# Attention of a hybrid encoder layer in steps of both heads, with 256-query output tiles, a normalisation spread over two pairs and four Fourier table buffers

## The edit

Attention goes in *steps* instead of items: a step is a bank of scores of each of the pair's two heads, so 8 steps a pair (4 where d is 16). In `scores` the matmuls of the two heads alternate, chunk by chunk: rows 0 to 63, rows 64 to 127, and so on, each head into its own bank; four banks are for scores now, two for output. TensorE's order is scores of the next step, the dense tiles of this step, values of this step. ScalarE and VectorE do both heads of the next step one after the other (`exps`, `muls`) before they turn to what this step leaves them, and `PT` has two buffers of two heads.

An output bank now holds 256 queries of both heads. For dilations 1 and 4 these tiles are shifted by 64 queries (`pieces_of`), so that step i completes tile i; odd chunks fall into two pieces. `add_out` copies or adds both heads at once, in two instructions where a tile spans two residue classes.

Dense work comes in whole tiles (`dense_step`): one projection tile a step (two where d is 16), and two value tiles in the first two pairs. The projections run two tiles further ahead: the first two of pair 1 are done in `load_stage`, and the last two steps of a pair (the last step where d is 16) make the first two tiles of the pair after the next.

The normalisation of a triple lies in the next triple's first two pairs: the reciprocal in step 6 of the first, one product a step in the second. `rbc` is half as large, and the broadcast comes in four quarters, of which the third and fourth wait until the products of the first and second are done.

There are four Fourier table buffers (the second two lie where `qk` and `PT` were). Tables 2 and 3 no longer wait for matmuls, and in SyncE's queue they stand behind the reload of the denominators.

```diff
+def pieces_of(d, q0, w):
+
+    lead = 0 if d == 16 else 64
+    out = []
+    pos = q0
+    while pos < q0 + w:
+        t = (pos + lead) // 256
+        end = min(q0 + w, 256 * (t + 1) - lead)
+        out.append((t, pos + lead - 256 * t, pos, end - pos))
+        pos = end
+    return out
+
+
+def tiles_of(d, step):
+
+    if d == 16:
+        return (2 * step, 2 * step + 1)
+    return (7, 8) if step == 7 else (step,)
+
+
+def dense_step(k, i):
+
+    out = [("v", k + 1, c) for c in (2 * i, 2 * i + 1)] if k < 2 else []
+    per = 2 if PAIRS[k][1] == 2 else 1
+    for n in range(i * per, (i + 1) * per):
+        kk, m = (k + 1, n + 2) if n < 6 else (k + 2, n - 6)
+        if kk < 12:
+            out.append(("proj", kk, m // 4, m % 4))
     return out
...
-    PT = at("PT", 192704, BF16, [3, 512])
-    rd = at("rd", 195808, F32, [32])
-    rbc = at("rbc", 196448, F32, [2, S], parts=64)
+    PT = at("PT", 192704, BF16, [2, 2, 512])
+    rd = at("rd", 196800, F32, [32])
+    rbc = at("rbc", 196928, F32, [2, H], parts=64)
...
-    dftb = at("dftb", 137248, BF16, [2, 8, 512])
+    dftb = [at("dftb0", 137248, BF16, [2, 8, 512]), at("dftb1", 180064, BF16, [2, 8, 512])]
...
+    STEPS = [(k, i) for k in range(12) for i in range(4 if PAIRS[k][1] == 2 else 8)]
+    LAST_PV = (11, 3, 1)
...
+            def scores(k, i):
...
+                vs = [v for v in VIS[GROUPS[PAIRS[k][1]][1]] if v[3] == i]
+                bks = []
+                for e2 in range(2):
+                    key = (s, k, i, e2)
+                    bks.append(take(("score",) + key, (a_exp, key), sturn[0] % 4))
+                    sturn[0] += 1
+                for n, (c, q0, w, _, bcol) in enumerate(vs):
+                    for e2 in range(2):
+                        r = slice(64 * e2, 64 * e2 + 64)
+                        ins = pe.matmul(bks[e2][:, bcol:bcol + w], qk[r, k % 2, 1, c * 128:(c + 1) * 128],
+                                        qk[r, k % 2, 0, q0:q0 + w], start=n == 0, stop=False, skip_group_check=True)
+                        if n == len(vs) - 1:
+                            ins.then_inc(score.sem, score.tick((s, k, i, e2)))
...
-                for e2, bi in its[:2]:
-                    scores(e2, bi)
-                dense = dense_of(s, k)
-                for ii, it in enumerate(its):
-                    if ii + 2 < len(its):
-                        scores(*its[ii + 2])
-                    for _ in range(dense_rate(k)):
-                        next(dense, None)
-                    if ii > 0:
-                        values(*its[ii - 1], (FIRST[k] + ii - 1) % 3)
-                for _ in dense:
-                    pass
-                values(*its[-1], (FIRST[k] + len(its) - 1) % 3)
+                vs = [v for v in VIS[d] if v[3] == i]
+                for part in range(2 if d == 16 else 1):
+                    for e2 in range(2):
+                        if part == 0:
+                            pe.wait_ge(d_mul.sem, d_mul.at((s, k, i, e2)))
+                        for (c, q0, w, _, bcol) in (vs[2 * part:2 * part + 2] if d == 16 else vs):
+                            for t, col, pos, n in pieces_of(d, q0, w):
+                                first = (k, t) not in obank
+                                if first:
+                                    obank[k, t] = take(("o", s, k, t), (d_acc, (s, k, t)), 4 + oturn[0] % 2)
+                                    oturn[0] += 1
+                                ins = pe.matmul(obank[k, t][0:65, 256 * e2 + col:256 * e2 + col + n],
+                                                V[:, g, c, 2 * pp + e2, :],
+                                                PT[:, par, e2, bcol + pos - q0:bcol + pos - q0 + n],
+                                                start=first, stop=False, skip_group_check=True)
+                    ins.then_inc(pv.sem, pv.tick((s, k, i, part)))
+
+            scores(0, 0)
+            for n, (k, i) in enumerate(STEPS):
+                if n + 1 < len(STEPS):
+                    scores(*STEPS[n + 1])
+                for t in dense_step(k, i):
+                    for _ in (v_tile if t[0] == "v" else proj_tile)(s, *t[1:], b=6 + dturn[0] % 2):
+                        pass
+                    dturn[0] += 1
+                values(k, i, n % 2)
...
+            for tq in range(2):
+                for _ in proj_tile(s, 1, 0, tq):
+                    pass
...
+        def exps(s, n):
...
+            if n >= 2:
+                kp, ip = STEPS[n - 2]
+                act.wait_ge(pv.sem, pv.at((s, kp, ip, 1 if PAIRS[kp][1] == 2 else 0)))
...
+        def product(s, pp, n):
+
+            e2, q = n // 4, n // 2
+            cs = cs512(n % 4)
+            if n % 2 == 0:
+                dve.wait_ge(rden_in[q % 2].sem, rden_in[q % 2].at((s, pp, q)))
+            if n == 0:
+                dve.wait_ge(d_acc.sem, d_acc.at((s, 3 * pp + 2, 7)))
+            dve.tensor_tensor(out=attnT[64 * e2:64 * e2 + 64, pp, cs], in0=acc[pp % 2][0:64, e2, cs],
+                              in1=rbc[:, q % 2, 512 * (n % 2):512 * (n % 2) + 512],
+                              op=ALU.mult).then_inc(d_attn.sem, d_attn.tick((s, pp, n)))
...
+            muls(s, 0)
+            for n, (k, i) in enumerate(STEPS):
                 pp, g = PAIRS[k]
-                d = GROUPS[g][1]
...
+                if n + 1 < len(STEPS):
+                    muls(s, n + 1)
+                if g == 0 and pp > 0 and i == 6:
+                    reciprocals(s, pp - 1)
+                if g == 1 and pp > 0:
+                    product(s, pp - 1, i)
+                for t in tiles_of(GROUPS[g][1], i):
+                    add_out(s, k, t)
...
-            if n >= 2:
-                sp.wait_ge(f_mm.sem, f_mm.at((s, "pq"[n % 2], 0, 2 if n % 2 == 0 else 1)))
-            sp.dma_start(out=dftb[:, n % 2], in_=dft_d[n // 2, n % 2]).then_inc(
-                dft_in[n % 2].sem, dft_in[n % 2].tick((s, n), 16))
+            sp.dma_start(out=dftb[n // 2][:, n % 2], in_=dft_d[n // 2, n % 2]).then_inc(
+                dft_in[n].sem, dft_in[n].tick(s, 16))
...
+        def rdenominators(s, pp):
             sp.wait_ge(d_rec.sem, d_rec.at((s, pp)))
             sp.dma_start(out=rden_s.rearrange("o (p j) -> (o p) j", j=32), in_=rd).then_inc(
                 rden_out.sem, rden_out.tick((s, pp), 16))
             sp.wait_ge(rden_out.sem, rden_out.at((s, pp)))
-            if pp > 0:
-                sp.wait_ge(d_attn.sem, d_attn.at((s, pp - 1, 7)))
-            sp.dma_start(out=rbc.rearrange("p e t -> p (e t)"), in_=rden_s.to_broadcast([64, 2 * S])).then_inc(
-                rden_in.sem, rden_in.tick((s, pp), 16))
+            for q in range(4):
+                if q >= 2:
+                    sp.wait_ge(d_attn.sem, d_attn.at((s, pp, 2 * q - 3)))
+                elif pp > 0:
+                    sp.wait_ge(d_attn.sem, d_attn.at((s, pp - 1, 2 * q + 5)))
+                sp.dma_start(out=rbc[:, q % 2, :], in_=rden_s[:, q * H:(q + 1) * H].to_broadcast([64, H])).then_inc(
+                    rden_in[q % 2].sem, rden_in[q % 2].tick((s, pp, q), 16))
...
             for pp in range(3):
                 denominators(s, pp)
+                rdenominators(s, pp)
...
             denominators(s, 3)
             load_dft(s, 2)
             load_dft(s, 3)
+            rdenominators(s, 3)
```

233 lines of the change are left out of this document (84 added, 149 removed).

## What the kernel has to compute

```
proj = x @ w_in                      # q, k, v of 24 heads of 64; u_f (512); two gates (1024 each)
for g, (window, dilation) in enumerate(((128,1),(512,4),(2048,16))):     # 8 heads each
    # query i attends to keys i + m*dilation, |m| <= 64, with a T5 bias by distance
    out[g], lse[g] = dilated_window_attention(q_g, k_g, v_g, rel_bias_g)
attn   = sum_g softmax_g(lse)[g] * out[g]                                # 8 heads of 64
y      = sigmoid(gate_a) * (attn @ w_attn_out) \
       + sigmoid(gate_f) * (real(fft2(u_f)) @ w_fourier_out)
h      = layer_norm(alpha * x + y @ w_out)
out    = layer_norm(alpha * h + square(relu(h @ w_up + b_up)) @ w_down + b_down)
```

## Where the time went without the edit

| | us |
|---|---|
| median of three runs | 2483.66 (2480.3 to 2486.26) |
| profiled execution | 2486.26 |
| its span, slowest core (core 2) | 2484.6 |
| other cores' spans | 2460.1 to 2481.4 |
| PE busy in the span | 2221.4 (89%), granted clock 0.959 |
| DVE, ACT, POOL busy | 1074.1, 780.7, 171.3 |
| attention, first sequence (111.07 to 469.62) | 358.55 |
| attention, second sequence (1359.54 to 1684.87) | 325.33 |
| Fourier, first sequence, up to the merge's first output matmul (469.62 to 538.19) | 68.57 |

### Profiler output for the unedited kernel

The page is one execution under the profiler, slowest core; times in us unless marked ns, Lnnn a source line. Parts: engine busy times, 40 slices in busy tenths (PEclk is TensorE's granted clock), DMA queues, the critical chain, the costliest instruction groups (busy, mean ns, idle before and its releaser), DMA issues.

```text
span 2484.6 us, 33575 instructions; the slowest of 8 cores (2460.1 to 2484.6 us)
## 1 busy us (share of the span) xinstructions
PE 2221.4 (89%) x11166; PEld 1092.0 (44%) x11378; DVE 1074.1 (43%) x1928; ACT 780.7 (31%) x1434; POOL 171.3 (7%) x202
## 2 busy tenths in 40 slices
PE   2999887879979999999938999997999899999996
PEld 1554333524434444444424554444444344444443
DVE  0223554533454454545132246665344444444442
ACT  0544443312233232323013444542222422223220
POOL 0000000000000020202020000000000001011012
PEclk9999898889989999999969999998999899999998
DMA  9515445354324453535365011215212344544342
GB/s 190 113 26 68 70 69 86 81 127 76 58 85 165 141 178 129 188 122 180 120 142 142 9 18 35 44 27 137 69 26 68 110 153 146 176 140 166 135 155 101
DMA packets 51303, 265.41 MB, mean 107 GB/s; under 512 B 7794, under 2 KB 7922, under 8 KB 30716
## 3 DMA queue, kind: packets, MB, share of 16 engines
q1 hardware_dynamic: 37540, 207.16, 24.6%
q0 software_dynamic: 13600, 56.10, 14.3%
HBM read 302.27 MB, written 35.91 MB: 136 GB/s over the span
## 4 chain that ended last, share of the span: by engine, by line
PE 78%; DMA 13%; DVE 4%; issue 3%; ACT 1%; POOL 1%; SPq 0%; DVEq 0%; POOLq 0%; ACTq 0%
PE bank L520 17%; PE bank L507 17%; PE bank L291 11%; PE bank L441 9%; PE bank L279 7%; PE bank L452 5%; PE bank L462 4%; DMA xs<-x 3%; DMA den_s<-acc 3%; PE bank L333 3%; DMA rbc<-rden_s 2%; PE bank L350 2%; DMA rd<-den_s 1%; DMA rden_s<-rd 1%; PE bank L264 1%
## 5 line engine op out<-in xcount | busy, mean ns | idle before, releaser
L507 PE MATMUL bank<-h1T,wup 128*128 128x512 bf16 x2000 | 447.3, 381 | 14.8 <-ACT ah1T L679 8.6
L520 PE MATMUL bank<-hidT,wdn 128*128 128x512 bf16 x2016 | 446.0, 379 | 2.2 <-DMA wdn<-wdn_s 0.5
L291 PE MATMUL bank<-xT,wqk 128*128 128x512 bf16 x1482 | 377.8, 388 | 6.6 <-issue 4.5
L507 PEld LDWEIGHTS bank<-h1T,wup 128*128 128x128 bf16 x2048 | 200.7, 98 | 251.9 <-issue 19.6
L520 PEld LDWEIGHTS bank<-hidT,wdn 128*128 128x128 bf16 x2048 | 200.3, 98 | 241.1 <-issue 1.0
L703 ACT ACTIVATE hidT<-rr 128x512 bf16<-128x512 f32 x256 | 161.2, 630 | 359.8 <-DVE rr L955 359.0
L955 DVE TENSOR_SCALAR rr<-bank,pvec 128x512 f32<-128x512 f32 x256 | 189.6, 749 | 178.9 <-PE bank L507 174.3
L441 PE MATMUL bank<-xT,wg 128*128 128x512 bf16 x1000 | 230.5, 380 | 1.5 <-issue 0.3
L623 ACT ACTIVATE PT<-bank 128x448 bf16<-128x448 f32 (+1 forms) x320 | 177.6, 568 | 127.3 <-PE bank L350 102.9
L817 DVE TENSOR_TENSOR PT<-PT,tab 128x448 bf16<-128x448 bf16 (+1 forms) x320 | 129.3, 407 | 181.4 <-ACT PT L623 178.7
L291 PEld LDWEIGHTS bank<-xT,wqk 128*128 128x128 bf16 x1536 | 133.1, 99 | 164.9 <-issue 44.0
(11 more groups left out here) (95 smaller groups left out, 1744.8 us busy)
## 6 DMA issues: line engine op xcount, KB each, us to landing
wup<-wup_s SPq DMA_DIRECT2D x64, 1024.0 KB, 5.9
wdn<-wdn_s SPq DMA_DIRECT2D x64, 1024.0 KB, 4.8
xs<-x SPq DMA_DIRECT2D x32, 512.0 KB, 5.1
xr<-x SPq DMA_DIRECT2D x32, 512.0 KB, 4.2
out<-zn SPq DMA_DIRECT2D x32, 512.0 KB, 6.8
wqk<-wqk POOLq DMA_DIRECT2D x24, 512.0 KB, 7.7
wup_s<-wup POOLq DMA_DIRECT2D x8, 1024.0 KB, 15.0
rbc<-rden_s SPq DMA_DIRECT2D x8, 1024.0 KB, 7.4
```

Source lines behind the costliest of these rows:

```text
L291: ins = pe.matmul(bk[:, :], wqk[:, k % 2, which, dc, :], xT[:, dc, cs512(tq)], start=dc == 0, stop=dc == 7)
L507: ins = pe.matmul(bk[:, :], wup[:, n % 2, dc, j * 128:(j + 1) * 128], h1T[:, dc, :], start=dc == 0, stop=dc == 7)
L520: ins = pe.matmul(bk[:, :], wdn[:, n % 2, fc, :], hidT[:, fc, :], start=fc == 0, stop=fc == 31)
```

## Forecast, written ahead of the run

TensorE was taken to bound attention, with transfer stalls added in the first sequence. From 2486.3 us, attention terms -76.4, stalls -5 and Fourier -16 gave 2389, stated as 2388 us; own range 2368 to 2410, 2352 to 2432 with the next two cases.

## On the chip

Run time went down by 3.3%.

The changed kernel takes 2400.6 us (median of 2399.7 to 2401.2 in three undisturbed executions; times below are of such executions), the kernel before 2482.8 us beside it: a ratio of 0.9668, with an interval from 0.9649 to 0.9687. A second set of executions beside the experiments gave 2399.1 us and 0.9664 (0.9644 to 0.9683). So it is faster by 82 us, where the forecast's sum had 97 from the profiled execution (2486.3 to 2389). The time lies inside the range and 13 us above the point.

The account below looks back on a forecast made before the run.

Parts of the forecast that it names:

- Row halves: Attention scores: the two heads' matmuls on opposite row halves run side by side, halving their stream, -16.2 us per sequence.
- Visits: TensorE in attention: 80 instead of 160 visits to the scores, 0.22 us each, -17.4 us per sequence.
- Pair boundaries: TensorE's wait for the last projection tile, 0.9 us at 11 boundaries, mostly goes: -8.4 us per sequence.
- Small waits: Mid-stage attention: a third of TensorE's 9.4 us wait for mask products goes, -3 us per sequence, bounds 0 and 7.
- End of attention: After dense tiles run out VectorE sets the pace: 17 us against 10.8, a cost of 6 us per sequence.
- the two moved tiles: Two projection tiles, 3.5 us, leave attention and stand ahead of it: no gain, no loss overall.
- the narrower matmuls: Shifted output tiles cut odd chunks: 80 more value matmuls per sequence at 0.01 us each, a cost of 0.8 us.
- Stalls: First attention: transfer stalls move to the broadcast at two triples, 2 x 14 = 28 us against 33.2 lost before: -5.
- The rival in which small transfers pass the casts: First attention: small transfers pass the weight casts, so no stall, -28 us, 2360; chance 0.14 for no stall.
- Fourier stage: TensorE's 15.61 us table wait goes, normalisation is late next: -11 us in the first sequence, -5 in the second, together -16.
- fed by quarters they should end at about 515 instead of 520.4: Fourier stage: the last triple's normalisation products, fed by a broadcast in four quarters, end at that earlier time.
- the additions' wait for late tables: First Fourier stage: 5 us before the merge's first output matmul, taken as the second half of the additions waiting.

Follow-up runs that it names:

- Score blocks: Changed kernel with each step's score matmuls as all of head 0, then all of head 1, instead of alternating heads: 2409.3 us, 0.9689.

## Looking back

### Why the prediction was near, and where it failed

**Row halves: right.** The step's four matmuls take 0.30 us in the chain, 0.3 was forecast, the step 2.52 against 2.5, and opposite halves start 2 ns apart. What it is worth no run measures by itself, as the other order of the heads changed nothing. An estimate from the rows: two items to a step are 0.40 us; less one visit at 0.18 to 0.21, some 0.2 is left for the halves, where 0.19 was forecast.

**Visits: the price right, the count wrong.** 0.18 to 0.21 us against 0.22. But the forecast counted 160 visits, and in the order of TensorE's matmuls there are 130 up to the last dense tile: at each of eleven boundaries the first three visits stood together already (the earlier trace rows has twelve score matmuls at once), and eight stand behind the last dense tile, where VectorE sets the pace. Now there are 74. 56 saved at 0.19 make 10.6 us a sequence instead of 17.4: a step of the prediction that failed, by 7.

**Pair boundaries: right in kind, too large.** TensorE's waits for a last projection tile were 6.1 us at eleven boundaries and are 1.8 at three: 4.3, where 8.4 were forecast, because the 0.9 us of the earlier trace rows held a passage that any visit has. Before and now:

```profile
PE bank L333 <- ACT qk L568: 6.1, 11, 0.7
...
PE bank L340 <- ACT qk L569: 1.8, 3, 0.6
```

**Small waits: about right.** Up to the last dense tile of the second attention the value matmuls waited 7.2 us for a mask product and wait 3.6 for an addition: 3.6 gone, where 3 were forecast. Whether that is because products come one at a time was not tested.

```profile
PE bank L350 <- DVE PT L817: 7.2, 5, 3.0
...
PE bank L364 <- DVE acc L795: 3.6, 2, 2.5
```

**End of attention.** The stretch behind the last dense tile is 15.7 us against a forecast of 17.

Together the second attention was to lose 41.7 us (38.2 and the two moved tiles) and lost 37.6 on these two cores, 35 to 36 by the medians. The terms as they came out do not explain that much: 10.6 for the visits, 16.2 for the halves, 4.3, 3.6 and 3.5 for boundaries, small waits and tiles, less 4.9 for the end and 0.8 for the narrower matmuls, are 32.5. So 3 to 5 us of gain stand in no term that a run or row measures. They hid part of the two misses: luck, whose cause stays open.

**Stalls: right in place and mechanism; two sizes off, and they cancel.** Counted from the weight load's issue (244.72) the first quarter was to land at 18 us and lands at 20.3, since the store ends 0.2 us behind the cast and not 1 us ahead of it. TensorE waits 12.27 us at the first place and 10.49 at the second, where 9.6 each were forecast. Behind each stall 4.5 us were forecast for matmuls at the lower clock; the dense tile there takes 1.5 us longer than the next one (at the first place 3.36 against 1.90; behind the 12.27 idle us the granted clock is 0.50, the lower level, from 266.8 to 268.0, 0.59 in the mean to 271.5, and 1.00, the upper, in the 3.5 us after that).

```profile
267.88 3.36 PE L303 MATMUL bank<-xT,wqk 128*128 128x512 bf16 x8
...
271.86 1.90 PE L303 MATMUL bank<-xT,wqk 128*128 128x512 bf16 x8
```

So the two stalls cost about 26 us against a forecast of 28, and that the first attention as a whole lost 45.5 us against 46.7 is in part luck. The rival in which small transfers pass the casts fell. It came from the Trainium skill, "DMA: Bandwidth & Descriptors", section "Queues, rings and completion order", where each engine takes turns between queues packet by packet; the store of 16 KB took 14.62 us beside a cast, 4.59 beside a weight load and 1.40 beside neither, so taking turns did not let it through.

**Fourier stage: the step that failed most.** 16 us were forecast and 3.8 came (6 to 7 by the medians). TensorE's wait for tables went, as said. What failed is "fed by quarters they should end at about 515 instead of 520.4". Counted from the last value matmul the products ended at 50.7 us before and were to end at 45.3; they ended at 52.6. The quarter had been taken at its quiet price, 3.5, and behind four tables and the weights it took 9.18; the store and reload before it grew as well, from 15.52 and 4.96 to 17.58 and 5.30. In the second sequence the products end 4 us later than before (2.5 by the medians). Only the additions' wait for late tables was gained, the 5 us that the prediction named. The experiments show both sides: tables later, and the stage waits for tables (+8); normalisation earlier, and it waits for tables again; two tables out of the stage, and it waits for nothing.

```profile
471.73 15.52 DMA den_s<-acc
```

Of the 11.6 us between forecast and profiled time, 12 are the Fourier stages and 5 the attentions, less 6 that merge and MLP stages were shorter, which I had not forecast. Of these 6 the traces put 5 down to chance: the last MLP stage of the kernel before took 576.7 us on its slowest core, the longest of the eight, but 571.7 in the median, against 570.7 and 570.4 now. Without that the forecast would have been some 17 us off.

### What to carry to other kernels

Count visits in the order in which the engine meets them, and count only those in the stretch where that engine sets the pace. A small transfer in a chain of waits is priced by what is in flight ahead of it, here 1.4 to 14.6 us for the same 16 KB; before giving a wait away to a larger buffer, ask which small transfer will then stand beside the big ones, and take big transfers out of the stage rather than reorder them in it.

### What the runs showed of the hardware

Score matmuls on the two row halves start as if from a line of each half: in all 124 steps of four under "Score blocks" a matmul of the other half that stands later in the program started some 0.1 us (72 to 180 ns) earlier than one ahead of it. A visit to half-height matmuls costs 0.18 to 0.21 us where it streams about 0.1 us of columns on both halves (twice as many visits), and 0.22 where one half streams 0.19. A store of 16 KB on SyncE's queue that found a weight load or a cast of GpSimd's in flight landed 0.15 to 0.20 us behind it, eight times of eight. The first attention differs by up to 9 us among the cores of one execution, most of it in two waits for transfers, so that the slowest core's profile overstates what an edit of such a wait gives.
